# At the head of an up-projection, the first panel's second block product ahead of the second panel's first

### What does this kernel compute?

```python
def swiglu(u, w_up, w_down):
    h = u @ w_up
    a, b = jnp.split(h, 2, axis=-1)
    return (jax.nn.silu(a) * b) @ w_down

# in each of the DEPTH = 2 layers
u = rmsnorm(x, ng[0]) * (1.0 + sc1) + sh1
x = x + 0.5 * g1 * swiglu(u, P['w_ffn_up'][l, 0], P['w_ffn_down'][l, 0])
...
u = rmsnorm(x, ng[2]) * (1.0 + sc3) + sh3
x = x + 0.5 * g3 * swiglu(u, P['w_ffn_up'][l, 1], P['w_ffn_down'][l, 1])
```

### What does the change do?

At the head, M2 of panel 0 with its wait is issued ahead of M1 of panel 1. The table `up_product`, which tells the other engines how many products have ended when a named one has, follows that order. Nothing else is altered.

```diff
 def up_product(q, name):
     if q < 2:
-        return {"M1": (1, 2), "M2": (3, 10), "M6": (4, 9), "M7": (5, 11), "M5": (6, 12), "M4": (7, 13),
+        return {"M1": (1, 3), "M2": (2, 10), "M6": (4, 9), "M7": (5, 11), "M5": (6, 12), "M4": (7, 13),
                 "M3": (8, 14)}[name][q]
...
                     if q == 0:
                         panel(l, f"up{f}", place)
                         product(bx, w(0, 0), tok(0, 0), True, u0=0)
+                        pe_.wait_ge(wi_act.sem, wi_act.upto(l, 3 * unit + 1))
+                        product(bx, w(4, 0), tok(4, 0), False, u0=4)
                         s1 = panel(l, f"up{f}", up_place(f, 1))
                         product(3, lambda k: ring[:, s1, k * 256:k * 256 + P], tok(0, 0), True)
-                        pe_.wait_ge(wi_act.sem, wi_act.upto(l, 3 * unit + 1))
-                        product(bx, w(4, 0), tok(4, 0), False, u0=4)
```

### What did one profiled run look like?

One profiled execution on the slowest core, in us unless ns is written; L12 is line 12 of the kernel. 1 busy time (PEld: TensorE's weight loads), 2 busy tenths in 40 slices (PEclk: granted clock), 3 DMA queues, 4 the chain that ended last, 5 costly groups with the idle time before them and its releaser, 6 DMA issues.

```text
span 3264.3 us, 42565 instructions
## 1 busy us (share of the span) xinstructions
PE 3181.2 (97%) x17648; PEld 2514.6 (77%) x17648; DVE 1156.8 (35%) x2169; ACT 469.7 (14%) x844; POOL 856.3 (26%) x741
## 2 busy tenths in 40 slices
PE   7999999999999999999989999999999999999998
PEld 4777887677777778888867778876777777788787
DVE  3222322353232463344232223324433234633432
ACT  2000002413110120000020000034021111200000
POOL 2333330210000234344333333311100003343442
PEclk9999999999999999999999999999999999999999
DMA  6444323431111222222254443233311103222221
GB/s 262 181 161 175 113 81 104 142 120 43 45 50 49 83 77 91 78 79 83 85 220 173 157 174 106 88 111 116 120 49 50 49 33 108 74 81 78 78 81 63
DMA packets 72288, 335.32 MB, mean 103 GB/s; under 512 B 10401, under 2 KB 27553, under 8 KB 38945
## 3 DMA queue, kind: packets, MB, share of 16 engines
q1 hardware_dynamic: 63360, 312.03, 26.4%
q0 software_dynamic: 6176, 16.79, 1.7%
q10 hardware_dynamic: 2560, 3.80, 0.3%
HBM read 326.55 MB, written 6.02 MB: 102 GB/s over the span
## 4 chain that ended last, share of the span: by engine, by line
PE 92%; DVE 3%; ACT 3%; DMA 1%; issue 1%; SPq 0%; DVEq 0%; ACTq 0%
PE ps L660 91%; ACT ws L1378 1%; DVE ws L1648 1%; ACT L1378 1%; DVE proj L1648 1%; DMA lp<-params 0%; DMA ring<-w_up 0%; DVE ws L1651 0%; DMA ring<-w_ada 0%; DVE y L1648 0%; DVE x L1651 0%; ACT proj L1378 0%; DVE masked_room L1994 0%; PE ps L715 0%; ACT u L1378 0%
## 5 line engine op out<-in xcount | busy, mean ns | idle before, releaser
L660 PE MATMUL ps<-u,ring 128*128 128x272 f32 x4608 | 1160.1, 402 | 31.4 <-ACT u L1378 19.7
L660 PEld LDWEIGHTS ps<-u,ring 128*128 128x128 f32 x4608 | 869.8, 193 | 252.5 <-issue 57.3
L1648 DVE TENSOR_TENSOR ws<-ws,ps 128x272 f32<-128x272 f32 (+2 forms) x778 | 346.7, 451 | 1518.6 <-PE ps L660 1509.1
L629 POOL TENSOR_TENSOR masked_room<-ring 128x512 f32<-128x512 f32 (+1 forms) x76 | 96.0, 1263 | 1363.3 <-DVE pause L2320 694.4
L660 PE MATMUL ps<-y,ring 128*128 128x272 f32 x1376 | 352.9, 394 | 2.9 <-DVE proj L1648 2.9
L1378 ACT ACTIVATE ws<-ps 128x272 f32<-128x272 f32 (+1 forms) x398 | 155.1, 396 | 1354.0 <-PE ps L660 1353.7
L660 PE MATMUL ps<-y,masked_room 128*128 128x272 f32 x1296 | 316.0, 393 | 6.7 <-DVE ws L1648 6.7
L660 PE MATMUL ps<-y,ws 128*128 128x272 f32 x1296 | 315.9, 393 | 1.2 <-DVE ws L1648 1.2
L660 PEld LDWEIGHTS ps<-y,ring 128*128 128x128 f32 x1376 | 262.3, 191 | 58.6 <-DVE proj L1648 4.4
L660 PEld LDWEIGHTS ps<-y,masked_room 128*128 128x128 f32 x1296 | 245.4, 190 | 60.3 <-issue 9.9
L660 PEld LDWEIGHTS ps<-y,ws 128*128 128x128 f32 x1296 | 245.7, 190 | 54.2 <-issue 4.0
(11 more groups left out here) (195 smaller groups left out, 2613.2 us busy)
## 6 DMA issues: line engine op xcount, KB each, us to landing
ring<-w_up SPq DMA_DIRECT2D x88, 1024.0 KB, 4.8
ring<-w_ada SPq DMA_DIRECT2D x72, 1024.0 KB, 4.9
ring<-w_down SPq DMA_DIRECT2D x32, 1024.0 KB, 4.7
ring<-w_gate SPq DMA_DIRECT2D x32, 1024.0 KB, 4.8
ring<-w_in SPq DMA_DIRECT2D x22, 1024.0 KB, 4.7
ws<-cache SPq DMA_DIRECT2D x128, 128.0 KB, 3.1
ws<-cache POOLq DMA_DIRECT2D x128, 128.0 KB, 3.4
ring<-w_down SPq DMA_DIRECT2D x16, 768.0 KB, 4.1
```

What stands on the lines that cost most here:

```text
L629: nc.gpsimd.tensor_tensor(sums[:, 0], a21, a22, ALU.add).then_inc(w_sums.sem, 1)
L660: return nc.tensor.matmul(out, lhsT, rhs, start=start, stop=stop, skip_group_check=skip)
L1648: return V.tensor_tensor(out, a, b, op)
```

### How long did it take before?

| | before |
|---|---|
| median of 3 runs | 3264.64 us (3262.07 to 3265.42) |
| profiled execution, its own time / span | 3265.99 / 3264.3 us |
| TensorE matmuls busy | 3181.2 us (97% of the span) |
| VectorE / ScalarE / GpSimd busy | 1156.8 / 469.7 / 856.3 us |
| chain that ended last | PE 92%, DVE 3%, ACT 3%, DMA 1% |
| granted TensorE clock, 2824.5 to 2828.5 us, each us | 0.50 |
| granted TensorE clock, 2829.5 to 2834.5 us, each us | 1.00 |

### What was predicted before the run?

TensorE was taken to bound the kernel, waiting at up-projection heads on a chain through ScalarE. Terms 1.1 + 1.1 + 1.8 - 0.1 = 3.9 us, plus 1 us for the clock, gave 3269.5 us, range 3266 to 3274.5.

### Did it help?

New time over old: 1.0020, so close to no change.

| | before | changed |
|---|---|---|
| median of 13 executions each, taken side by side | 3264.26 us (3261.22 to 3267.06) | 3270.12 us (3267.57 to 3276.01) |
| ratio to before, 95% interval | | 1.0020 (1.0013 to 1.0027) |
| profiled execution, its own time / span | 3265.99 / 3264.3 us | 3267.57 / 3265.9 us |

The change costs 5.9 us by the medians and 6.5 us by the ratio (3264.26 x 0.0020; interval 4.2 to 8.8 us). The profiled execution of the changed kernel is the shortest of its 13, so the two traces differ by less, 1.6 us of span. They are read here by stretches, and not by their sum.

The account below looks back on a forecast made before the run.

Parts of the forecast that it names:

- The second up-projections, 1.1 us each: Heads of both layers' second up-projections: TensorE idles until ScalarE's copy, then runs two products of 1.8 us; next product 1.1 us later.
- The allowance of 1 us for a later rise of the clock: New idle stretch may postpone the clock's rise; each postponed head costs 1 to 2 us more; 1 us allowed in all.
- the 3.9 us of plain displacement: Sum over the four up-projection heads before the clock allowance: 1.1 + 1.1 + 1.8 - 0.1 us.
- The first up-projection of layer 0, 0.1 us gained: Layer 0's first head: second panel's transfer ended the wait just after the copy, so order hardly matters; 0.1 us gained.
- The first up-projection of layer 1, 1.8 us lost: Layer 1's first head: TensorE already waited 0.23 us for the copy; the whole filler moves behind it, 1.8 us lost.
- The way to no loss at all: Later products wait on VectorE's token sums anyway and absorb the shift; only layer 0's gain stays: 3264.5 us.

### Why the prediction came out, and which step missed

**The main cause.** At the head of an up-projection, the first product of panel 1 (the panel-1 product) had kept TensorE busy while ScalarE had not yet copied panel 0's first block product out of its bank; the second block product needs that copy. The change puts the panel-1 product behind the second block product and so uncovers the wait. At layer 1's second up-projection TensorE's matmuls ran without a gap before; after the change TensorE stands idle for 1.16 us until the copy, and the panel-1 product follows later. ScalarE's program has the copy behind the eight chunks of normalised tokens that it writes first. With the new order kept and the copy made behind the sixth chunk in place of the eighth, the gap shrinks to 0.49 us and the kernel takes 3264.43 us against 3264.89 before: -0.7 us by the ratio (-3.6 to 2.3), where the change had cost 6.5 us (4.2 to 8.8). The displaced product by itself accounts for 3.3 to 3.9 of these us: about 1.05 us at each of the two second up-projections' heads and 1.2 to 1.8 us at layer 1's first. What is beyond that goes, as far as it is known, with TensorE's clock.

Not all that the early copy gives back is the gap. The four heads in that kernel's trace are still 1.0 us longer than before, and its mean clock, 0.9892 against 0.9885, means by estimate 4 to 5 us less at half the clock, which is worth up to about 2 us. The early copy was not run with the old order.

The forecast was 3269.5 us in a range of 3266 to 3274.5; measured were 3270.12 us. The change is 0.18% by the medians and 0.20% by the ratio, on the border between the outcome that was given a chance of 0.72 (within 0.2%) and the one given 0.25 (slower by more).

**The second up-projections, 1.1 us each.** The prediction let TensorE idle until the copy's end and then run two products one after the other. The size held: from ScalarE's first token chunk to the product that follows the moved ones, the two heads (layer 0, layer 1) took 8.86 and 8.81 us before and 9.86 us each after the change. Inside the step two figures were a little off. The first product took 3.96 us and not 3.7, so the idle stretch was 1.16 us and not the 1.6 of the working, which changes nothing in the sum, as the end of the copy decides. The two products took 3.77 us to the start of the next and not 3.6; the 1.8 us for eight matmuls was put down to a row that says 2.00.

The displacement is not all that happens there. With the new order at these two heads alone the kernel lost 4.2 us (1.3 to 7.5), and in that kernel's trace one head took 11.41 us, because the clock stayed at 0.50 through the idle stretch and 16 matmuls took 5.47 us in place of 3.93. By averages over the traces the two heads lose 3.3 us, 2.1 by displacement and 1.2 by the clock.

**The allowance of 1 us for a later rise of the clock.** The prediction let the new idle stretch put off the clock's rise and priced that at 1 to 2 us for each head where it happens. The price held: 1.5 to 1.6 us in the traces (11.41 and 11.48 us against 9.86). The rise was late at two of the six traced second heads with the new order and an unfilled idle stretch of 1.16 to 1.18 us, and at none of ten others (old order, stretch filled, or early copy), which fits the mechanism but does not show it. The sum set aside was probably too small: the measured total stands 2.0 us (medians) to 2.6 us (ratio) above the 3.9 us of plain displacement, and a repeat of the changed kernel stood further above (ratio 1.0024). As a remainder the clock's share is thus about 2 us. The mean clocks give less: 0.9882 in the eight executions of that repeat against 0.9887 in the 18 of before that ran beside them is by estimate about 3 us more at half the clock, at most 1.5 us of time. With the idle stretch of the second heads filled by a second issue of the first product, work was added and the mean fell from 3271.99 to 3269.45 us, with a mean clock of 0.9895; that difference is only just clear of the scatter, and the second heads in the two traces differ by only 0.2 us.

**The first up-projection of layer 0, 0.1 us gained.** This step missed. The prediction had the order hardly matter, because the transfer of panel 1's weights ended TensorE's wait just after the copy. The order itself did matter as little as that: the 16 matmuls began 6.1 us after the first chunk in place of 6.2. But the clock came up sooner. They took 3.93 us in the changed kernel's trace and 6.95 us before, and over four traces with the new order the head lasted 9.85 to 11.54 us where two with the old one show 12.98 and 13.01. The prediction had counted the clock as a cost alone; here it gave about 2 us back. Why it rose sooner was not isolated.

**The first up-projection of layer 1, 1.8 us lost.** The prediction moved the whole panel-1 product behind the copy, since TensorE was said to wait 0.23 us for the copy even before the change. That wait is one of the weight loads only. The matmuls ran through without a gap in the trace before:

```profile
1659.24 7.23 PE L660 MATMUL ps<-u,ring 128*128 128x272 f32 x24 [2.42 <-ACT u L1378]
```

The size of the displacement held all the same: at an equal stretch of lower clock (3.4 us) the head lasted 9.85 us with the new order against 8.02 and 8.68 with the old, 1.2 to 1.8 us more. With longer stretches it lasted 11.29 to 12.82 us, so the average loss is nearer 3 us. The two first heads together lose 1.1 us by these averages, where the prediction had 1.7, and with the new order there alone the kernel took 3265.93 us, 1.0 us (-2.0 to 3.9) above before. That the total came out close is partly luck: one first head gained 1.9 us more than forecast and the other lost 1.3 us more.

**The way to no loss at all**, VectorE's token sums absorbing the shift, did not happen: at layer 1's second head the sums were ready at 2832.55 us and the product that needs them began at 2834.28, straight behind the displaced one.

**What stays open.** The clock's part changes from execution to execution, and each kernel has one or two traces. By averages over the traces the second heads give 3.3 us, layer 1's first 3.1 and layer 0's first -2.0, 4.4 us in all, of 5.9 to 6.5 measured; the rest was not traced. That the idle stretch is what keeps the clock down is argued and not shown: at layer 1's first head the lower clock lasted 10.2 us also when the idle stretch was filled, though it then began ahead of the first chunk.

### What carries over to other kernels?

Work that another result does not need yet can be worth its place just because it covers a wait; before moving it, find what the engine would wait for in its stead and when the engine that releases it is free. A semaphore wait on a short copy can really be a wait for everything queued ahead of that copy in its engine's program, and moving the copy forward takes it away. Near a rise of TensorE's clock, price an idle stretch by the matmuls behind it at both levels, and look at more than one execution.

### What did the runs show of the hardware?

The same instructions at the same head ran at different clocks in two executions of one kernel: 16 matmuls behind the same 1.16 us of idle time took 3.93 us in one trace and 5.56 us in the other, and the lower level lasted 6.8 us in the first and 10.2 us in the second. Over the whole of these two executions it lasted 61.4 and 71.6 us, and they took 3267.57 and 3270.30 us. With eight matmul records more in each of the four idle stretches the kernel was no slower than the changed one by its ratio (1.0012 against 1.0020), and its times lay within 3.2 us, where the changed kernel's lay within 8.4 and 6.4 us in its two sets. Filling the second heads alone did not narrow them: 9.4 us.

The Trainium skill, TensorE: Matmul & The Clock Gate, Part 1, describes the lower level as the default, which activity of the engine releases, and says that the number of matmuls it catches differs between runs of one kernel. The traces agree: at layer 1's second head of the changed kernel the clock was at 0.50 after 4.78 us without a matmul, rose inside the idle stretch in one of its traces and during the 16 matmuls behind it in the other.
